# Pair 4's weight work placed among the sample scores, the cache walk one pair later, and new key and value rows read back from memory

**Profile.** The page is one execution under the profiler, slowest core; times in us unless marked ns, Lnnn a source line. Parts: engine busy times, 40 slices in busy tenths (PEclk is TensorE's granted clock), DMA queues, the critical chain, the costliest instruction groups (busy, mean ns, idle before and its releaser), DMA issues.

```text
span 1774.2 us, 32403 instructions
## 1 busy us (share of the span) xinstructions
PE 1735.7 (98%) x13634; PEld 1689.2 (95%) x13634; DVE 1052.0 (59%) x1193; ACT 688.1 (39%) x848; POOL 538.2 (30%) x432
## 2 busy tenths in 40 slices
PE   9899989999999999999999999999999999999997
PEld 9769989999988999999999999999999999999996
DVE  5979988799997432355446544455444554455543
ACT  5534433544444555333333333333333333233332
POOL 1627777889866668200231000000000000000001
PEclk9999999999999999999999999999999999999999
DMA  8616557989979965544454444444444444444442
GB/s 312 204 48 181 178 175 268 338 304 330 315 269 314 328 240 156 219 166 165 167 189 155 161 163 164 164 166 166 166 166 166 166 166 165 161 162 161 160 164 101
DMA packets 74512, 350.87 MB, mean 198 GB/s; under 512 B 9058, under 2 KB 11234, under 8 KB 53380
## 3 DMA queue, kind: packets, MB, share of 16 engines
q1 hardware_dynamic: 50304, 269.32, 44.7%
q0 software_dynamic: 19584, 71.31, 11.4%
q10 hardware_dynamic: 4516, 8.71, 1.3%
HBM read 342.86 MB, written 6.44 MB: 197 GB/s over the span
## 4 chain that ended last, share of the span: by engine, by line
PE 80%; DVE 16%; POOL 1%; issue 1%; DMA 1%; ACT 0%; POOLq 0%; ACTq 0%; DVEq 0%
PE PM L448 19%; PE PM L450 19%; PE PM L449 19%; PE PM L428 6%; PE PM L430 6%; PE PM L429 6%; DVE ix L1391 2%; DVE scw L1393 2%; DVE scw L1390 2%; PE PM L410 1%; PE PM L799 1%; DVE VL L1215 1%; DVE lg L1450 1%; DVE kv L1449 1%; DVE mask L1323 1%
## 5 line engine op out<-in xcount | busy, mean ns | idle before, releaser
L865 ACT ACTIVATE WH<-wring 128x2048 fp32r<-128x2048 f32 (+1 forms) x163 | 307.3, 1885 | 679.9 <-PE PM L450 676.1
L1601 DVE TENSOR_TENSOR WL<-wring,WH 128x2048 fp32r<-128x2048 f32 x159 | 364.6, 2293 | 341.0 <-ACT WH L865 340.9
L1732 POOL TENSOR_TENSOR VL<-wring,VH 128x512 fp32r<-128x512 f32 x274 | 358.1, 1316 | 180.3 <-ACT VH L865 175.7
L428 PE MATMUL PM<-hH,VH 128*128 128x288 f32 x1312 | 398.8, 304 | 10.0 <-POOL VL L1732 6.5
L429 PE MATMUL PM<-hL,VH 128*128 128x288 f32 x1312 | 389.1, 297 | 0.0
L430 PE MATMUL PM<-hH,VL 128*128 128x288 f32 x1312 | 387.8, 296 | 0.0
L448 PE MATMUL PM<-XH,WH 128*128 128x288 f32 x1280 | 379.1, 296 | 1.5 <-DVE WL L1608 1.5
L448 PE MATMUL PM<-YH,WH 128*128 128x288 f32 x1280 | 379.4, 296 | 0.0
L449 PE MATMUL PM<-YL,WH 128*128 128x288 f32 x1280 | 377.6, 295 | 0.0
L449 PE MATMUL PM<-XL,WH 128*128 128x288 f32 x1280 | 377.6, 295 | 0.0
L450 PE MATMUL PM<-XH,WL 128*128 128x288 f32 x1280 | 376.3, 294 | 0.0
(11 more groups left out here) (280 smaller groups left out, 1703.1 us busy)
## 6 DMA issues: line engine op xcount, KB each, us to landing
wring<-w_in SPq DMA_DIRECT2D x176, 512.0 KB
wring<-w_mlp_in SPq DMA_DIRECT2D x64, 1024.0 KB
wring<-w_mlp_out SPq DMA_DIRECT2D x64, 1024.0 KB
wring<-w_o SPq DMA_DIRECT2D x16, 1024.0 KB
wring<-w_pb SPq DMA_DIRECT2D x8, 1024.0 KB
wring<-w_pa SPq DMA_DIRECT2D x8, 1024.0 KB
xT<-x_t SPq DMA_DIRECT2D x1, 2304.0 KB, 10.0
kv<-x_prompt SPq DMA_DIRECT2D x2, 1024.0 KB, 8.6
```

Source lines behind the costliest of these rows:

```text
L428: pe.matmul(out, vh, th[:, k, :], start=(k == 0), stop=False)
L865: return act.activation(out, in_, ACT.Copy, **kw)
L1601: dve.tensor_tensor(WL[:, i % 2], wring[:, i % 2], WH[:, i % 2], ALU.subtract).then_inc(S["wl_ready"], 1)
L1732: pool.tensor_tensor(VL[:, u % 4], r, VH[:, u % 4], ALU.subtract).then_inc(S["vl_pool"], 1)
```

**Starting point.**

| what | before |
|---|---|
| time, median of 3 (range) | 1773.06 us (1772.83 to 1774.95) |
| profiled execution, its own time | 1776.01 us |
| its span | 1774.2 us |
| PE busy | 1735.7 us (98%) |
| DVE busy | 1052.0 us (59%) |
| ACT / POOL busy | 688.1 / 538.2 us (39% / 30%) |
| matmuls that spread the new key rows / value rows (L726) | 2.2 / 2.2 us |
| DMA share in 300:340 us | 0.91 |

**Reference program.**

```python
p = rmsnorm(x, g) @ w_in              # q, k, v, qi, ki, wi, cx, cb, cc, ga, gb
# samples: indexer scores over 2048 cached keys and the 4 new ones
s = einsum('bthd,bsd->bths', qi, ki) * IDX_DIM ** -0.5
score = einsum('bths,bth->bts', relu(s), wi * IDX_HEADS ** -0.5)
_, idx = top_k(score, 256)            # a row list for each of the 32 sample tokens
ks, vs = cache_k[phys, off], cache_v[phys, off]    # or the new rows, where idx >= past
out = softmax(q . ks * HEAD_DIM ** -0.5 + rel_bias[bucket]) . vs
u = cc * cx                           # 3-tap causal conv, 8 channel tiles of 128
m = sigmoid(ga) * (out @ w_pa) + sigmoid(gb) * ((cb * conv(u)) @ w_pb)
x = x + m @ w_o;  x = x + relu(norm(x) @ w_mlp_in) ** 2 @ w_mlp_out
```

**Modification.**

- Pair 4's first four eighths run between parts of the sample scoring (`samples(j)` after eighth j); the scores use banks 4 and 5 only, since pair 4 needs banks 0 and 1.
- The bias table is one matmul for all heads and one broadcast store in place of 16 matmuls and 8 stores.
- `KP` and `VP` are one pair later, `PICK` moves the spreading of the row list from the second to the first half of pair KP-1, and GpSimd makes four more low parts ahead of the first gather; VectorE makes the low part of unit 8*KP+6.
- The 16 bias matmuls of the one-hot rows are spread over four eighths.
- The new key and value rows are read back from the outputs in memory with a broadcast, in place of 8 matmuls and 4 copies.
- The samples' convolution is 5 operations on all 8 tiles; the prompt's taps go by two tiles.

```diff
-KP, VP = 14, 30
+KP, VP = 15, 31
-PICK = 1
+PICK = 0
-    return p < 2 or KP < p < VP and j in (2, 6) or VP <= p < VP + 8 and j % 2 == 1
+    return p < 2 or u == 8 * KP + 6 or KP < p < VP and j in (2, 6) or VP <= p < VP + 8 and j % 2 == 1
...
-                for e in range(2):
-                    r = slice(NB * e, NB * e + NB)
-                    pe.matmul(bank(6 + e, 0, TW), rb[r, h + e:h + e + 1].to_broadcast([NB, P]), const("onehot")[r, :],
-                              start=True, stop=True).then_inc(S["tab_done"], 1)
+            def bias_table():
+                pe.wait_ge(S["rb_in"], 16)
+                pe.matmul(bank(6, 0, TW, H), rb[:], const("onehot")[0:NB, :], start=True, stop=True).then_inc(S["tab_done"], 1)
...
+            def samples(j):
+                if j == 0:
+                    prompt_scores(14)
+                    turn_keys(1)
+                    pe.wait_ge(S["wc_copied"], 1)
+                    pe.wait_ge(S["qs_copied"], 4)
+                    pe.wait_ge(S["pscore_relu"], IH)
+                elif j == 1:
+                    ask(0)
...
+                elif j == 2:
+                    for b in range(1, DB):
+                        ask(b)
...
+                else:
+                    combine(DB - 1)
...
+            turn_keys(0)
+            prompt_scores(12)
+            win_half(4, 0, samples)
+            win_half(4, 1)
+            bias_table()
             pe.wait_ge(S["scomb_added"], 4)
-            for p in range(4, 8):
-                win_half(p, 0)
-                win_half(p, 1)
-                tabs2(2 * (p - 4))
+            pairs(5, 8)
...
+                for g in range(*((0, 3), (3, 8), (8, 13), (13, 16))[j]):
+                    m = pe.matmul(bank(5, 4 * H * g, 4 * H), onebT[:, g * P:g * P + P], rbk[:], start=True, stop=True)
...
+            win_half(KP + 1, 1, bias_at)
...
-                elif n < 16:
-                    src, half = kn if n < 14 else vn, n % 2
-                    pe.wait_ge(S["nat_copied"], 10 if n < 14 else 12)
-                    m = pe.matmul(out, const("rnew", NS), src[:, 512 * half:512 * half + 512], start=True, stop=True)
...
+                    for t in range(DT):
+                        act.dma_start(rows[t:P:DT, :], O[name].rearrange("(b t) w -> t b w", t=DT)[t].unsqueeze(1).to_broadcast([DB, DT, AW])
+                                      ).then_inc(S["kn_in" if p == KP + 4 else "vn_in"], 16)
...
+            lows(UNIT * KP + 7)
...
+                for j in range(3):
+                    w = gcol[:, 3 * KT + CT * j:3 * KT + CT * j + CT].unsqueeze(2).unsqueeze(3).to_broadcast([P, CT, DB, DT])
+                    step(dve.tensor_tensor(part if j else x, us[:, :, :, j:j + DT], w, ALU.mult))
+                    if j:
+                        step(dve.tensor_tensor(x, x, part, ALU.add))
...
-            lows(UNIT * KP)
+            lows(UNIT * KP + 4)
             pool.wait_ge(S["rows_ready"], 1)
             pool.wait_ge(S["q_wide"], 2)
             for n in range(UNITS + RK):
-                lows(UNIT * KP + n if n < RK else unit_end(n - RK) + 4)
+                lows(UNIT * KP + 4 + n if n < RK else unit_end(n - RK) + 4)
                 gather(n)
```

More of the change, by code:

```diff
@@ L56 @@
 SEGS = [QI0, Q0, K0, V0, CX0, CC0, CB0]
-CONST_P = [("ident", P), ("rs", 4 * P), ("rall", P), ("rnew", P), ("s32", NS), ("b4", P), ("ok4", 4),
+CONST_P = [("ident", P), ("rs", 4 * P), ("rall", P), ("s32", NS), ("b4", P), ("ok4", 4),
            ("iota", NPG), ("tpos", 1), ("nd", DT), ("lo", NB), ("npos", DT), ("par", 1)]
 CONST_E = [("onehot", TW), ("amask", DB * P), ("causal", 3 * P), ("pgsel", P), ("r8", 1)]
-KP, VP = 14, 30
+KP, VP = 15, 31
 AP0 = VP + 1
@@ L178, in build @@
         qstep = sb("qstep", [P, 8])
-        rb = sb("rb", [2 * NB, H])
+        rb = sb("rb", [NB, H])
         rbs = sb("rbs", [NB, H])
@@ L251, in build @@
         stN, uN = zf[0:2 * DB, 0:AW], zf[0:18, AW:2 * AW]
-        table = view(uv, 0, [2, TW])
+        table = view(uv, 0, [TW], H)
         rl, rln = view(uv, 0, [2, 2, 512]), uv[0:ID, 2048:2048 + NS]
@@ L276, in build @@
             "kiwi_done kiwi_copied  kin_copied kept_out amat_ready wc_turned wc_copied "
-            "tab_done tab_copied bias_in consts_set early_free "
+            "tab_done tab_copied tab_out kn_in vn_in bias_in consts_set early_free "
             "win_evac chunk_used vl_pool vl_dve ptf_ready ptw_read newpos_read rbk_ready qn_turned qn_copied q_wide rows_ready oneb_ready oneb_turned oneb_copied "
@@ L282, in build @@
             "plog_done plog_read pmax_ready pexp_done pprob_ready pt_turned pt_copied po_done po_copied "
-            "unit_read conv_done tmax_ready tmax_turned tmax_wide tmax_back lg_shifted lg_exp lsum_ready lsum_wide "
+            "unit_read conv_done soft_ready soft_turned lg_shifted lg_exp "
             "sp_ready unit_summed o_copied ot_done ot_copied "
@@ L291, in build @@
         xt_in = [ctx.enter_context(nc.semaphore(f"xt_in{i}")) for i in range(len(XT_PIECES))]
-        tabs = [ctx.enter_context(nc.semaphore(f"table_out{i}")) for i in range(2)]
         scratch = nc.dram_tensor("bias_scratch", [H, P * (TW + 1)], F32, kind="Internal").ap()
@@ L353, in _ @@
             eng.dma_start(cp[:, P:], I["const_p"][:, P:]).then_inc(S["consts_in"], 16)
-            for e in range(2):
-                eng.dma_start(rb[NB * e:NB * e + NB, :], I["rel_bias"]).then_inc(S["rb_in"], 16)
+            eng.dma_start(rb[:], I["rel_bias"]).then_inc(S["rb_in"], 16)
             eng.dma_start(rbs[1:NB, :], I["rel_bias"][0:NB - 1, :]).then_inc(S["small_in"], 16)
@@ L603, in scores @@
                 pe.wait_ge(S["kp_copied"], 2 * b + 2)
-                if b >= 2:
-                    pe.wait_ge(S["sscore_relu"], 2 * b - 2)
                 q = qs2[:, b].rearrange("p h t -> p (h t)")
                 for c in range(2):
+                    if b:
+                        pe.wait_ge(S["sscore_relu"], 2 * b - 1 + c)
                     for e in range(2):
                         r, o = ID * e, ID * (e ^ c)
-                        m = pe.matmul(PM[o:o + ID, 4 * (b % 2) + c, :], q[r:r + ID, :], kiP[r:r + ID, b % 2, 512 * c:512 * c + 512],
+                        m = pe.matmul(PM[o:o + ID, 4 + c, :], q[r:r + ID, :], kiP[r:r + ID, b % 2, 512 * c:512 * c + 512],
                                       start=True, stop=True)
@@ L619, in combine, with ask @@
                 m.then_inc(S["scomb_done"], 1)
[L621 to L628, removed]
-                scores(b)
-                if b == 0:
+            def ask(b):
+                scores(b)
+                if b + 2 < DB:
+                    turn_keys(b + 2)
+                if b:
+                    combine(b - 1)
+            def samples(j):
[7 more added lines that the diff above has]
+                    ask(0)
                     for i in range(DB):
@@ L634, in _ @@
                     m.then_inc(S["snew_done"], 1)
[L635 to L647, removed]
+                elif j == 2:
+                    for b in range(1, DB):
+                        ask(b)
+                    pe.wait_ge(S["snew_relu"], 1)
+                    for i in range(DB):
+                        m = pe.matmul(bank(3, ID, DT, NS), Wc[0:ID, i, 0:NS], rln[:, DT * i:DT * i + DT], start=(i == 0), stop=(i == DB - 1))
+                    m.then_inc(S["snew_done"], 1)
+                else:
+                    combine(DB - 1)
+                    pe.wait_ge(S["consts_in"], 16)
+                    pe.wait_ge(S["ptf_ready"], 1)
+                    pe.wait_ge(S["kp_copied"], 2 * DB)
+                    pe.matmul(bank(5, 0, NPG), const("rall", NS), ptf[:], start=True, stop=True).then_inc(S["spread_done"], 1)
+            turn_keys(0)
[3 more added lines that the diff above has]
+            bias_table()
             pe.wait_ge(S["scomb_added"], 4)
-            for p in range(4, 8):
-                win_half(p, 0)
-                win_half(p, 1)
-                tabs2(2 * (p - 4))
+            pairs(5, 8)
             win_half(8, 0)
@@ L662, in _ @@
             pe.wait_ge(S["qn_copied"], 2)
-            pe.wait_ge(S["tab_copied"], H)
+            pe.wait_ge(S["tab_copied"], 1)
             for half in range(2):
@@ L694, in _, with bias_at @@
             oneb_turn(3)
[L695 to L704, removed]
+            def bias_at(j):
+                if j == 0:
+                    pe.wait_ge(S["oneb_copied"], 4)
+                    pe.wait_ge(S["rbk_ready"], 4)
+                    for s in range(4):
+                        m = pe.matmul(bank(4, 0, 1), const("rs", NS)[:, s * P:s * P + P], comb[:, UNITS, s:s + 1],
+                                      start=(s == 0), stop=(s == 3))
+                    m.then_inc(S["spread_done"], 1)
+                for g in range(*((0, 3), (3, 8), (8, 13), (13, 16))[j]):
+                    m = pe.matmul(bank(5, 4 * H * g, 4 * H), onebT[:, g * P:g * P + P], rbk[:], start=True, stop=True)
+                if j == 3:
```

(104 more changed lines are left out.)

**Estimate beforehand.** TensorE, busy for 98% of the span, was taken to set the time; work removed (about 7.8 us) and waits saved came to 18 us, less 2 us for DMA: 16 us, so 1757 us, range 1749 to 1767 us.

**Effect.** The kernel needs nearly the same time, 0.48% less.

| what | before | after |
|---|---|---|
| time, median of 6 (range) | 1774.01 us (1772.83 to 1776.27) | 1766.28 us (1763.97 to 1767.74) |
| ratio, 95% interval | 1 | 0.9952 [0.9942, 0.9962] |
| span of the profiled execution | 1774.2 us | 1764.4 us |
| PE busy | 1735.7 us | 1727.0 us |
| new rows spread by matmuls | 4.4 us | none |

The kernel is 7.7 us faster, inside the forecast range of 1749 to 1767 us by 0.7 us at its slow end, which is less than its runs scatter; the forecast was a gain of 16 us. The spans are 9.8 us apart, since the profiled execution of the kernel before took 2.0 us more than the median.

The account below looks back on a forecast made before the run.

Parts of the forecast that it names:

- The stall at the first gathers: At 250 to 270 us TensorE loses about 8 us; the later keys end this, 4 us new waiting, 4 us remain.
- Idle time ahead of the sample scores: TensorE idles 4.6 of 10 us there; pair 4's first two eighths fill about 3 us, next two delay list 3 us.
- The table's matmuls: Bias table: 15 of the 16 matmuls go, about 3.4 of 3.7 us of TensorE work removed.
- The new rows' matmuls: Spreading the new key rows by TensorE goes, 2.2 us of work removed, with as much for the values.
- The bias matmuls among the eighths: Narrow bias matmuls run at granted clock 0.66 over 10 us; spread among eighths, they give back 2 us.
- The 2 us held back for DMA beside the keys: With the keys the DMA share is already 0.91 and a faster TensorE asks for more: 2 us set against the gain.
- VectorE behind the walk: Batched sample convolution frees VectorE where TensorE waits 4.1 us for it, worth about 1.5 us.

**Why the forecast had the direction right and the size doubled.**

The main cause of the gain is the move of the walk over the gathered keys by one pair of weight work, together with four more low parts ahead of its first gather: when the walk ends, TensorE has done one pair (12.8 us) more, and the end comes only 6.2 us later (VectorE's last sum starts at 484.29 us for 478.14 us). With this move alone, on the kernel before, the kernel takes 3.0 us less (ratio 0.9983 [0.9973, 0.9993]), and TensorE's waits for low parts at 140 to 300 us, 6.1 us before, are gone. With the walk alone put back by its pair, all other edits kept, 6.9 us of the gain go and the kernel takes 1773.23 us (ratio 0.9991 [0.9981, 1.0]): TensorE comes to the row list half a pair earlier and stands 5.1 us for it. So without the later pair the other edits, the four low parts among them, are together worth about 1.6 us, hardly more than the measurement is uncertain.

The walk itself did not become shorter. From the spreading of the row list to the last sum it is 232.4 us for 232.6 us, and 233.1 us with the move alone. From the first gather it looks 7.9 us shorter (217.6 us for 225.5 us), since the first gather now stands behind four low parts; with the walk put back it is 216.5 us, and the kernel still gains next to nothing. Which part of the 3.0 us the later pair gives and which the four low parts is open: no run has one of them alone on the kernel before.

- **The stall at the first gathers, put at 8 us, of which 4 us were to remain after a new wait at the row list: the step failed in part.** The hole at 250 to 270 us did go, 152 matmuls for 91. The new wait did not show after the change, since TensorE reached the list late, at 251.96 us, when it had been ready for 3 us; it did show, with 5.1 us, once the bias table's store was cut short and TensorE came early. A successor that was not in the sum came instead: four low parts ahead of the first gather put that gather at 266.70 us, the one-hots that follow the first key units came late, and TensorE waited 3.3 us for them and then ran at a granted clock of 0.66 over 10 us, 44 matmuls where its pace is 78. From 250 to 290 us it did 255 matmuls for 244, by their count some 1.4 us where 4 us were put.
- **Idle time ahead of the sample scores, put at 3 us: the term was about right, and the price set against it was too low.** The idle time fell by 2.5 us. The two eighths of pair 4 that lie inside the scoring were taken to put the list off by some 3 us. VectorE began its 256 largest at 120.37 us for 115.70 us, and with those two eighths moved behind the scoring, at 115.09 us: the price is 5.3 us.
- **The table's matmuls, put at 3.4 us of gain: here a cost was put at nothing.** They went (0.8 us for 3.7 us), but the one store that replaces eight held up a weight load for 17.34 us, and TensorE stood for 5.6 us and went on at half the rate for a while: 88 matmuls at 140 to 160 us, where the kernel with that store cut to a sixteenth does 153. The forecast looked at the DMA share with the keys, where it put 2 us, and not at this store.
- **The new rows' matmuls, put at 4.4 us of gain: wrong.** The step that failed is that work taken from TensorE comes off the time. With these matmuls put back the kernel took 1766.90 us, 0.5 us more than without them, with an interval of 3 us to either side. The walk ended at 484.17 and 484.29 us: without the matmuls VectorE was busy for 29.6 of the 30 us from 370 to 400 us, GpSimd waited 3.22 us for it before a gather, and TensorE waited 2.5 us for the low part behind that gather.
- **The bias matmuls among the eighths, put at 2 us: not settled.** Where they now lie the clock is 1.00, but it fell to 0.66 one pair earlier, at the one-hot turns. They were not run by themselves.
- **The 2 us held back for DMA beside the keys: not settled.** The DMA share was 0.88 for 0.91 at 300 to 340 us and 0.99 for 0.92 at 370 to 400 us, and no run tells what either cost.
- **VectorE behind the walk, put at 1.5 us: under-sized.** The stretch behind the walk gave 3.2 us, its waits for the spread columns went from 4.1 to 2.1 us. The later walk alone gives 1.1 us of it; which part of the rest is the batched convolution was not run.

Where the missing half went is shown by two repairs. One cuts the broadcast store of the bias table to 8 of its 128 copies and fills the bias tile from the prompt rows, so that its prompt bias is not the reference's; the other moves the two eighths of pair 4 behind the scoring, so that the row list is ready first.

| kernel | list spread at | span of the profiled execution | median less than after the change by |
|---|---|---|---|
| after the change | 251.89 us | 1764.4 us | |
| store cut short | 248.90 us | 1761.5 us | 0.7 us |
| list ready first | 251.62 us | 1764.1 us | 2.8 us |
| both | 243.68 us | 1755.1 us | 6.7 us |

By the times alone the single repairs cannot be told from no effect, as their intervals overlap with that of the change; both together can (ratio 0.9914 [0.9898, 0.9931] for 0.9952). The rows tell them apart: from the spreading of the list to the end of the span it is 1511.4 to 1512.6 us in all four kernels, so each is worth what it moves that spreading. The list is spread when both the list and TensorE are there. The eighths among the scores had put the list off by 5.2 us and the store had put TensorE off by about 8 us (251.96 us against the 243.8 us at which, with the store cut short, its wait of 5.1 us began), and each hid the other. With both repaired the gain is 15 us, about what was forecast; that it agrees is luck in part, since the 4.4 us of the new rows' matmuls are not in it.

The Trainium skill's page "DMA: Bandwidth & Descriptors", section "Rules for kernel authors", says that an outermost dimension of fewer than 16 confines a transfer to at most so many of the 16 DMA engines. The store's outermost dimension is the 8 heads, where the eight stores before had 128 partitions. By that rule a half of the engines would carry all of the store, and a weight load spread over all 16 would end with the slowest of them. The trace agrees with the effect, 17.34 us for one load, but shows no single DMA engine, and no run has one store with 128 partitions outermost, so that reading is not shown here.

**What to carry to other kernels.**

When a chain of another engine (here the row list and the key walk) meets the main engine, find the two times of arrival: removing work from either side is worth only what it moves the later one, and two delays of like size hide each other until both are taken away. Follow the chain from that meeting to its end as one interval, and count how much of the main engine's work is done at its end. Take care where the interval begins: from the spreading of the list the walk took 232 us before and after, and from the first gather, which other work can put off, it looked 7.9 us shorter. Before one large transfer replaces several small ones, look at what the stream beside it needs in that time.

**What the runs showed that was not expected.**

- **A store of 1.5 MB from 8 partitions slows the stream beside it more than its bytes do.** In the stretch 123:148 us the rows of the DMA queues are, first before, then after (packets, MB, share of 16 engines; q1 is the weights' queue, q10 the store's):

```profile
q1 hardware_dynamic: 1097, 3.97, 54.2%
q10 hardware_dynamic: 540, 0.75, 8.2%
```

```profile
q1 hardware_dynamic: 708, 2.58, 32.3%
q10 hardware_dynamic: 705, 1.08, 32.0%
```

  One packet of the store takes 0.18 us of an engine's time (32.0% of 16 times 25 us over 705), where before it took 0.06 us, and the weights get 2.58 MB through in place of 3.97 MB. With the store cut to 8 of its 128 copies the weights get 4.11 MB, and a packet of the few left (72, with a share of 3.3%) still takes 0.18 us: that time does not come from the size of the store.
- **Two small VectorE operations took five to six times as long while GpSimd made low parts.** They are the two that end the addresses of the row list, first before, when GpSimd stood idle, then after, when it was making the four extra low parts:

```profile
251.94 0.23 DVE L1432 SCALAR_TENSOR_TENSOR small<-dist,small 128x64 f32<-128x64 f32 x1
252.20 0.20 DVE L1433 CAST offs<-small 128x64 uint32<-128x64 f32 x1
```

```profile
257.90 1.20 DVE L1441 SCALAR_TENSOR_TENSOR small<-dist,small 128x64 f32<-128x64 f32 x1
259.14 1.19 DVE L1442 CAST offs<-small 128x64 uint32<-128x64 f32 x1
```

  About 1.0 us more each, near the 1.3 us of one low part, so these two add 2 us to the addresses; here that cost nothing, as GpSimd was not done with its low parts before 266.55 us. With the store cut short the first took 1.20 us beside a low part, and the second, in a gap between two low parts, 0.19 us. The Trainium skill's page "SBUF — State Buffer", section "SBUF: two separate sides", says that a shared pair of ports is locked for a whole instruction by a GpSimd operation or by a VectorE operation in a two-port mode or with two inputs in SBUF (this last only against a GpSimd operation that reads SBUF), whichever starts first, and that the other waits. The trace agrees in size, and does not show the ports.
- **After the two long stops here TensorE goes on at half the rate.** After the wait of 5.6 us its matmuls start 0.24 us apart (0.13 us otherwise), from 149 us on, with the granted clock at 0.83 over 140 to 160 us; after the one-hot wait of 3.3 us the same at 0.66 over 280 to 290 us. This is the lower of its two levels, 1.2 GHz. It stayed there for 5 to 6 us each time (148.5 to 154.6 us, 282.6 to 287.7 us), so behind each of these waits come, by an estimate from the two spacings, some 2.5 us that the row of waits does not tell.
